# Reordering the gate of a two-block model's second mixer: input read back during the scan, pooling projected first, the norm's factor moved into the output projection

## The edit

In the backward half of the scan, once the forward half has released `hT`, the DMA queue reads the hidden input back. The gate projects u first, then the z tiles, with one window mean and one pool product behind each of the first z tiles. Each z tile is squared right after its own product; the gain `g_ssd` is applied to the tile at once, and the norm's factor is not: the root of the mean square (`rms`) is found in the output projection, which multiplies the pooled tiles by it and the projected result by its reciprocal. The last tile's square and sum are made in the output projection too. The pieces of the projection are planned in the order that this needs. Lines removed in the gate are cut where they stand in the kernel above.

```diff
--- before.py
+++ after.py
@@ -1105,13 +1105,16 @@
     k.end()
-def output_phase(k, name, mix, first, halves, gate, keep, mod=None):
+def output_phase(k, name, mix, first, halves, gate, keep, mod=None, gated=None):
     nc = k.nc
     NM = MOD_P - CTX_P if mod is not None else 0
     with ExitStack() as mem:
         acc = mem.enter_context(nc.sbuf_tensor(f"{name}_acc", [P, 2, 512], F32))
         s_mm, s_sb, s_acc, s_sum, s_sq, s_ss, s_rt = (k.sem(f"{name}_{n}") for n in ("mm", "sb", "acc", "sum", "squares", "norm_sum", "root"))
+        if gated is not None:
+            gsq, rms = (mem.enter_context(nc.sbuf_tensor(f"{name}_{n}", [P, T], F32)) for n in ("gsq", "rms"))
+            s_gsq, s_gss, s_rms, s_pool = (k.sem(f"{name}_{n}") for n in ("gate_squares", "gate_sum", "gate_rms", "pool_scaled"))
         with nc.Block() as block:
             @block.sync
             def _(sp):
@@ -1140,10 +1143,15 @@
                             if u >= 4 and h == 0:
                                 pe.wait_ge(s_sb, u - 3)
                             for kk in range(KT):
+                                if gated is not None and h * KT + kk == XT:
+                                    pe.wait_ge(s_pool, POOL_G)
                                 last = nc.tensor.matmul(k.ps[m][:, :], w[:, kk, m * P:(m + 1) * P], mix[:, h * KT + kk, :],
                                                         start=h == 0 and kk == 0, stop=h == halves - 1 and kk == KT - 1)
                             if h == halves - 1:
                                 last.then_inc(s_mm, 1)
+                            if gated is not None and n == 0 and h == 0 and m == 0:
+                                pe.wait_ge(s_gsq, 1)
+                                nc.tensor.matmul(k.ps[6][:, :], k.c("ones"), gsq[:], start=False, stop=True).then_inc(s_gss, 1)
                             if h == halves - 1 and u >= 1:
                                 norm_sum(u - 1)
                             if 1 <= u <= NM:
@@ -1155,7 +1163,12 @@
             @block.scalar
             def _(act):
-                act.activation(k.warm[:], k.c("one"), ACT.Sqrt)
+                if gated is None:
+                    act.activation(k.warm[:], k.c("one"), ACT.Sqrt)
+                else:
+                    act.activation(gsq[:], gated, ACT.Square).then_inc(s_gsq, 1)
+                    act.wait_ge(s_gss, 1)
+                    act.activation(rms[:], k.ps[6][:, :], ACT.Sqrt, scale=1.0 / SSD_W, bias=k.c("eps")).then_inc(s_rms, 1)
                 for u in range(KT):
                     act.wait_ge(s_sb, u + 1)
                     act.activation(k.hT[:, u, :], k.xT[:, u, :], ACT.Square).then_inc(s_sq, 1)
@@ -1165,6 +1178,13 @@
             @block.vector
             def _(dve):
+                if gated is not None:
+                    dve.wait_ge(s_rms, 1)
+                    for g in range(POOL_G):
+                        dve.tensor_tensor(mix[:, XT + g, :], mix[:, XT + g, :], rms[:], ALU.mult).then_inc(s_pool, 1)
+                    dve.drain()
+                    dve.reciprocal(rms[:], rms[:])
+                    dve.drain()
                 for u in range(KT):
                     if u < NM:
                         w = k.piece(dve, mod + u)
@@ -1174,7 +1194,12 @@
                         dve.drain()
                         dve.tensor_copy(k.mark[:], k.c("one")).then_inc(k.used[k.slot[mod + u]], 1)
                     dve.wait_ge(s_mm, u + 1)
-                    dve.scalar_tensor_tensor(k.xT[:, u, :], k.ps[u % 4][:, :], gate(u), k.xT[:, u, :], ALU.mult, ALU.add).then_inc(s_sb, 1)
+                    if gated is None:
+                        dve.scalar_tensor_tensor(k.xT[:, u, :], k.ps[u % 4][:, :], gate(u), k.xT[:, u, :], ALU.mult, ALU.add).then_inc(s_sb, 1)
+                    else:
+                        dve.scalar_tensor_tensor(acc[:, u % 2, :], k.ps[u % 4][:, :], gate(u), rms[:], ALU.mult, ALU.mult)
+                        dve.drain()
+                        dve.tensor_tensor(k.xT[:, u, :], k.xT[:, u, :], acc[:, u % 2, :], ALU.add).then_inc(s_sb, 1)
                 if NM:
                     dve.wait_ge(s_sum, NM)
                     dve.tensor_tensor(k.mod2[:, 4 * CTX_P:, 0], k.ps[4][:, 4 * CTX_P:48], k.v("b_mod", 4 * CTX_P, 48), ALU.add)
@@ -2155,6 +2180,11 @@
         @block.sync
         def _(sp):
             k.send_pieces(sp, first + 2)
+
+            sp.wait_ge(s["pmm"], NF)
+            sp.wait_ge(s["ymm"], NF)
+            sp.dma_start(k.hT[:], k.a["spill_h"]).then_inc(s["h"], 16)
+            sp.wait_ge(s["h"], 16)
         @block.gpsimd
         def _(pool):
@@ -2349,103 +2379,109 @@
 def gate2_phase(k, t, first):
     nc = k.nc
     with ExitStack() as mem:
         sb = lambda n, s, d=F32: mem.enter_context(nc.sbuf_tensor(f"z_{n}", s, d))
-        zs, sq, r = sb("zs", [P, 2, T]), sb("sq", [P, 2, T]), sb("r", [P, T])
+        zs, sq = sb("zs", [P, 2, T]), sb("sq", [P, 2, T])
         ut, pw = sb("ut", [P, NT, T]), sb("pw", [P, POOL_G, P])
         pl = sb("pl", [P, 2, T])
-        names = ("h", "x", "pw", "mm", "silu", "y", "sq", "ss", "rt", "umm", "usb", "pmm", "psb", "omm", "osb")
+        names = ("x", "pw", "mm", "silu", "y", "sq", "ss", "umm", "usb", "pmm", "psb", "omm", "osb")
         s = {n: k.sem(f"z_{n}") for n in names}
         with nc.Block() as block:
             @block.sync
             def _(sp):
-                sp.dma_start(k.hT[:], k.a["spill_h"]).then_inc(s["h"], 16)
-                k.send_pieces(sp, first + 3)
+                sp.dma_start(pw[:], k.a["pool_w"]).then_inc(s["pw"], 16)
+                k.send_pieces(sp, first + 4)
                 sp.dma_start(k.xT[:], k.a["spill_x"]).then_inc(s["x"], 16)
...
                 k.send_pieces(sp, first + 4 + RING)
                 sp.wait_ge(s["x"], 16)
             @block.tensor
             def _(pe):
...
+                def window_means(g):
+                    if g >= 2:
+                        pe.wait_ge(s["psb"], g - 1)
+                    for i in range(NT):
+                        last = nc.tensor.matmul(k.ps[5 + 2 * (g % 2)][:, i * P:(i + 1) * P], ut[:, i, g * P:(g + 1) * P], k.c("pool", g * P, (g + 1) * P), start=True, stop=True)
+                    last.then_inc(s["pmm"], 1)
+                def pool_products(g):
+                    pe.wait_ge(s["psb"], g + 1)
+                    if g >= 2:
+                        pe.wait_ge(s["osb"], g - 1)
+                    nc.tensor.matmul(k.ps[3 + g % 2][:, :], pw[:, g, :], pl[:, g % 2, :], start=True, stop=True).then_inc(s["omm"], 1)
+                w = k.piece(pe, first)
+                for i in range(NT):
+                    if i >= 2:
+                        pe.wait_ge(s["usb"], i - 1)
+                    for kk in range(KT):
+                        last = nc.tensor.matmul(k.ps[3 + i % 2][:, :], k.hT[:, kk, i * P:(i + 1) * P], w[:, kk, :], start=kk == 0, stop=kk == KT - 1)
+                    last.then_inc(s["umm"], 1)
+                k.piece_done(first, bank=2)
                 for m in range(XT):
...
+                    w = k.piece(pe, first + 1 + m // 4)
                     if m >= 2:
                         pe.wait_ge(s["silu"], m - 1)
                     for kk in range(KT):
                         last = nc.tensor.matmul(k.ps[m % 2][:, :], w[:, kk, (m % 4) * P:(m % 4 + 1) * P], k.hT[:, kk, :], start=kk == 0, stop=kk == KT - 1)
                     last.then_inc(s["mm"], 1)
                     if m % 4 == 3:
...
+                        k.piece_done(first + 1 + m // 4, bank=2)
                     if m >= 1:
                         pe.wait_ge(s["sq"], m)
...
+                        nc.tensor.matmul(k.ps[6][:, :], k.c("ones"), sq[:, (m - 1) % 2, :], start=m == 1, stop=False).then_inc(s["ss"], 1)
+                    if m == 0:
+                        pe.wait_ge(s["usb"], NT)
+                        pe.wait_ge(s["pw"], 16)
+                    if m < POOL_G:
+                        window_means(m)
+                    if 1 <= m <= POOL_G:
+                        pool_products(m - 1)
             @block.scalar
             def _(act):
+                def squares(m):
+                    act.wait_ge(s["y"], m + 1)
+                    if m >= 2:
+                        act.wait_ge(s["ss"], m - 1)
+                    act.activation(sq[:, m % 2, :], t["zy"][:, m % 2, :], ACT.Square).then_inc(s["sq"], 1)
                 for m in range(XT):
                     act.wait_ge(s["mm"], m + 1)
                     if m >= 2:
                         act.wait_ge(s["y"], m - 1)
                     act.activation(zs[:, m % 2, :], k.ps[m % 2][:, :], ACT.Silu).then_inc(s["silu"], 1)
...
+                    if m < POOL_G:
+                        act.wait_ge(s["pmm"], m + 1)
+                        if m >= 2:
+                            act.wait_ge(s["omm"], m - 1)
+                        act.activation(pl[:, m % 2, :], k.ps[5 + 2 * (m % 2)][:, :], ACT.Copy).then_inc(s["psb"], 1)
```

(42 more changed lines are left out.)

## The computation

```python
def rmsnorm(h, w):
    hf = h.astype(jnp.float32)
    hf = hf * lax.rsqrt(jnp.mean(hf * hf, axis=-1, keepdims=True) + RMS_EPS)
    return (hf * w.astype(jnp.float32)).astype(h.dtype)

def pool_mixer(u, pool_w, pool_scale):
    n, wl, _ = u.shape
    ug = u.reshape(n, wl, POOL_GROUPS, POOL_GW)
    pooled = jnp.stack([centred_mean_minus_self(ug[:, :, g], w)
                        for g, w in enumerate(POOL_WINDOWS)], axis=2)
    y = jnp.einsum("nwgi,gio->nwgo", pooled, pool_w)
    return y.reshape(n, wl, POOL_W) * pool_scale

def mixer_out(y_ssd, z, y_pool, ssd_norm_w, w_out):
    y_ssd = rmsnorm(y_ssd * jax.nn.silu(z), ssd_norm_w)
    return jnp.concatenate([y_ssd, y_pool], axis=-1) @ w_out

        hx = modulate_2(rmsnorm(x, norm1_w[l]), sh1, sc1)
        p = hx @ w_in[l]
...
        u_pool = p[..., XBCDT_COLS + SSD_W:].reshape(b * rows, GRID_W, POOL_W)
        y_pool = pool_mixer(u_pool, pool_w[l], pool_scale[l]).reshape(b, L, POOL_W)
        x = x + g1 * mixer_out(y_x, p[..., XBCDT_COLS:XBCDT_COLS + SSD_W], y_pool,
                               ssd_norm_w[l], w_out[l])
```

## Where the time went without the edit

| | |
|---|---|
| median of three runs | 3081.45 us (3077.88 to 3094.13) |
| the profiled execution's own time | 3090.32 us |
| its span in the profile | 3088.7 us |
| TensorE busy | 2675.4 us (87%) |
| VectorE, ScalarE, GpSimd busy | 1142.9, 472.3, 372.2 us |
| mean granted TensorE clock | 0.918 |

### Its profile

The page is one execution under the profiler, slowest core; times in us unless marked ns, Lnnn a source line. Parts: engine busy times, 40 slices in busy tenths (PEclk is TensorE's granted clock), DMA queues, the critical chain, the costliest instruction groups (busy, mean ns, idle before and its releaser), DMA issues. The chain is left out here.

```text
span 3088.7 us, 30270 instructions
## 1 busy us (share of the span) xinstructions
PE 2675.4 (87%) x10734; PEld 1409.2 (46%) x10734; DVE 1142.9 (37%) x2161; ACT 472.3 (15%) x1035; POOL 372.2 (12%) x472
## 2 busy tenths in 40 slices
PE   6999798864888679989888964999999999999994
PEld 2446687532444345567533422344444444444442
DVE  3856564661111055538502042222222222222224
ACT  2212211020111021146110010000000000000002
POOL 0000242003111110018400002000000000000002
PEclk8996899887999879989999986999999999999996
DMA  6528101528999650020211009999999999999954
GB/s 274 217 104 279 45 1 34 211 84 313 380 383 383 245 204 30 1 82 1 113 55 55 0 2 358 414 399 408 405 406 406 394 399 406 408 405 407 395 232 145
DMA packets 117357, 732.45 MB, mean 237 GB/s; under 512 B 10900, under 2 KB 39828, under 8 KB 79316
## 3 DMA queue, kind: packets, MB, share of 16 engines
q1 hardware_dynamic: 94200, 655.42, 53.8%
q0 software_dynamic: 23072, 75.91, 6.7%
HBM read 663.40 MB, written 67.90 MB: 237 GB/s over the span
## 5 line engine op out<-in xcount | busy, mean ns | idle before, releaser
L1576 PE MATMUL bank<-ring,ex_xt 128*128 128x512 f32 x1232 | 555.0, 611 | 57.9 <-issue 35.9
L1576 PEld LDWEIGHTS bank<-ring,ex_xt 128*128 128x128 f32 x1232 | 239.8, 197 | 358.0 <-issue 356.5
L1585 PE MATMUL bank<-ring,ex_xt 128*64 128x512 f32 (+1 forms) x1792 | 315.8, 508 | 35.7 <-ACT ex_xt L1651 13.7
L1585 PEld LDWEIGHTS bank<-ring,ex_xt 128*64 128x64 f32 x1792 | 135.4, 138 | 200.6 <-issue 169.2
L1620 PE MATMUL bank<-ex_spare,ex_at 128*64 128x512 f32 x704 | 159.3, 596 | 0.0
L1609 PE MATMUL bank<-ex_spare,ex_at 128*128 128x512 f32 x344 | 154.6, 600 | 1.8 <-ACT ex_at L1670 1.8
L1665 ACT ACTIVATE ex_sg<-ex_hb 128x256 f32<-128x256 f32 x100 | 41.6, 416 | 700.1 <-DVE ex_hb L1707 700.1
L1937 PE MATMUL bank<-hT,ring 128*128 128x512 f32 x320 | 142.2, 598 | 3.9 <-ACT hT L1987 3.9
L1518 POOL DMA_DIRECT2D xs<-ex_yn x80 | 43.3, 541 | 783.3 <-DVE ex_yn L1720 778.9
L1705 DVE TENSOR_TENSOR ex_hb<-bank,ex_bw 128x512 f32<-128x512 f32 x68 | 47.0, 691 | 229.0 <-PE bank L1576 228.6
L1651 ACT ACTIVATE ex_xt<-bank 128x512 f32<-128x512 f32 x94 | 53.3, 596 | 479.7 <-PE bank L1557 479.7
(11 more groups left out here) (485 smaller groups left out, 3682.7 us busy)
## 6 DMA issues: line engine op xcount, KB each, us to landing
ring<-in_up SPq DMA_DIRECT2D x165, 2048.0 KB, 14.5
ex_spare<-in_down SPq DMA_DIRECT2D x49, 2048.0 KB, 14.9
hT<-in_down SPq DMA_DIRECT2D x17, 2048.0 KB, 18.1
ex_spare<-in_down SPq DMA_DIRECT2D x33, 1024.0 KB, 24.3
ring<-in_w_in SPq DMA_DIRECT2D x14, 2048.0 KB, 12.9
ring<-in_w_ada SPq DMA_DIRECT2D x12, 2048.0 KB, 8.2
ring<-in_w_mod SPq DMA_DIRECT2D x12, 2048.0 KB, 7.5
xs<-rn SPq DMA_DIRECT2D x1, 24320.0 KB, 74.2
```

Of the source, the lines that this page charges most:

```text
L1576: last = nc.tensor.matmul(k.ps[r][:, :], xt[:, kk * P:(kk + 1) * P], w[:, kk, :], **f)
L1585: last = nc.tensor.matmul(k.ps[r][o:o + HALF, 0:w.shape[-1]], xt[:, c:c + HALF], w, **f)
```

## Forecast, written ahead of the run

TensorE was taken as the bound: from the gate's start to the output projection, 127 us of work plus about 3.5 gives 130.5 instead of 167.6, 37 us less, other phases nearly even; forecast 3044 us, range 3034 to 3055.

## Timing with the edit

The kernel now needs 1.1% less time.

The changed kernel took 3052.52 us (median of four runs, 3048.83 to 3057.49) against 3086.71 us for the kernel before in the runs beside it (3077.88 to 3094.13): 34.2 us less, a ratio of 0.9891 with a 95% interval of 0.9857 to 0.9926. The profiled execution took 3050.8 us, with a span of 3049.2 us.

What follows compares the result with a forecast made beforehand.

Steps and rivals of the forecast that it cites:

- The wait for the input: Gate's start: TensorE waits from 1520.22 to 1528.24 for the input read back; reading it during the scan's backward half removes this.
- The squares: Gate's z tiles: squaring at once ends the wait behind the next Silu; a tile with its sum takes 7.7 us, not 9.2.
- The end of the gate: Before 1687.83: pooling and normalising tail, which left TensorE partly idle, move between the z tiles; no separate size given.
- The sum: Gate's start to output projection: TensorE's work 127 us plus about 3.5 for the end, 130.5 instead of 167.6.
- The last Silu, its VectorE passes and the barrier: Gate's end, after TensorE's 127 us: last Silu, two VectorE passes near 0.7 and the barrier take about 3.5 us.
- The slow start that the forecast left open: After the barrier: the new first tile may still start slowly; before, 12 matmuls took 7.75 us instead of 5.2.
- The output projection: It gains one sum (0.9 us) and one VectorE pass (0.7), may lose part of its slow start; these nearly cancel.
- The rival, a denser stream at half the clock: Whole new stretch at half clock: 127 us more, ending near 3170 us; given little, with slower at 0.01.

Runs made afterwards that it cites:

- a second series: The changed kernel run once more, unaltered, against the kernel before: 3040.74 us against 3085.75 (ratio 0.9857).

## Review

### Why the prediction was right

The main cause: TensorE had waited in the gate for things that other engines and the DMA queue did late, and these waits were taken away while its own work stayed the same (10734 matmuls, 2675.4 and then 2670.0 us busy). Its waits from the gate's start to the output projection were 34.1 us and are 5.0. Each row of this table adds one part of the change to the row above it, and the distance between the two is what that part is worth in the stretch from the gate's first instruction to the last sum of the output projection:

| step | stretch, us | worth, us |
|---|---|---|
| the kernel before | 287.7 | |
| square each tile at once | 271.1 | -16.6 |
| read the input during the scan | 263.5 | -7.6 |
| project the pooling first | 265.2 | +1.7 |
| norm's factor into the output projection | 250.7 | -14.5 |

Each row is one profile, and TensorE's first products in the gate took 1.9 to 3.1 us more in them than at full clock (0.2 in a second profile of the changed kernel). With this taken out the last two steps are +0.6 and -13.3 us.

- **The wait for the input, forecast at 8 us.** Right. TensorE began 8.02 us after the gate's first instruction and now begins after 0.04. Added to the kernel with the squares at once, the early read was worth 7.6 us; with the read put back into the changed kernel the stretch was 9.3 us longer, 1.3 of it a slower clock at the start. The scan lasts 141.6 us with or without it.
- **The squares, forecast to bring a z tile from 9.2 to 7.7 us.** Right: 7.72 us. Alone on the kernel before this saved 16.6 us of the stretch (0.7 of it in the output projection's first products), and the kernel took 3069.19 us instead of 3085.86. It is the largest single part, and it is an order of two instructions in ScalarE's queue: the Square of a tile was ready 1.3 us after its Silu began and stood behind the next tile's Silu, which needs TensorE's next 16 products; TensorE then waited for it with the sum, 12.9 us over 11 tiles, and a tile's period was 1.48 us longer. The Trainium skill, "TensorE: Matmul & The Clock Gate", section "Architectural detail: the array is 16× 32×32, not 1× 128×128", states that ScalarE's queue is strictly first in, first out. The trace agrees, with a Square that starts at 1553.91 us, right behind that Silu, though its input was written by 1545.54.
- **The end of the gate.** The size was right, the account loose. The forecast had the pooling and the norm's tail move between the z tiles together. The norm did not: its root and reciprocal now run on ScalarE and VectorE beside the first products of the output projection, which needs the root only at the 13th of its 16 k-tiles and the reciprocal at its first result (ready by 1662.09 us, first used at 1683.21), and its 12 scaled tiles are replaced by four (2.50 us) and by one more VectorE pass for each of the eight results. That is what pays: with the norm's chain put back into the gate VectorE worked alone for 11.4 us, TensorE stood for 13.1 us, and the stretch was 14.5 us longer. It pays wherever the pooling stands: with the pooling behind the z tiles the stretch was 263.5 us with the norm in the gate and 251.4 without. The pooling did move between the z tiles and gains nothing by that: put back behind them in the changed kernel it costs 0.7 us, and with the norm still in the gate the stretch was 1.7 us longer with the pooling first than behind, 1.1 of it a slower clock at the start. In the kernel before the pooling's products ran beside the norm's chain, and TensorE stood 5.5 us for that chain in between; moved away, they left the whole chain exposed.
- **The sum.** Work and barrier were added up, with TensorE at full clock: forecast 130.5 us from the gate's first instruction to the output projection's first product, measured 131.4 and 129.7 in two executions. The last Silu, its VectorE passes and the barrier took less than forecast (2.1 us behind the 0.86 of the last sum, instead of 3.5). The slow start that the forecast left open cost 1.9 us in the first (64 products in 29.40 us, 27.5 at full clock) and 0.2 in the second (27.70). That the first came within 1 us is in part luck: a start that the sum had left out made up for a barrier that it had put too high.
- **The output projection, forecast to come out even.** From its first product to its last sum it took 119.3 us instead of 120.1: the added sum and the longer tail are a little less than the slow start that went.
- **The rival, a denser stream at half the clock.** It was put near 3170 us and given little. It did not come: the 16 products of a z tile took 6.87 us to the start of the sum behind them, as they did at full clock before.
- **The time.** Forecast 3044 us, 37 less than the 3081.45 that the kernel before had shown; measured 3052.52, which is 8.5 more. Of this 5.3 us is the kernel before itself, at 3086.71 us in the runs beside it, and nearly all of the rest the smaller gain, 34.2 us. In a second series the gain was 45.0 us, while the stretch gave 37.0 and 38.7; the 95% intervals, 22.8 to 44.1 and 36.1 to 51.8 us less, both hold the forecast. The remainder is outside the stretch: the second profile's span was 46.5 us shorter than before's, 6.1 of it ahead of the gate and 1.7 behind the last sum, and the gate began anywhere between 1512.1 and 1525.1 us in the executions of eight profiles.

One other cure was not tried. In the kernel before, the root was ready at 1646.93 us, but the reciprocal stands in VectorE's program behind the four copies of u, and the last of these waits for TensorE's last u product; so the norm's 11.4 us began at 1667.45, when all of the u products that could have run beside it were done. It is the same fault of order as with the Square:

```profile
1646.04 20.76 PE L2391 MATMUL bank<-ring,hT 128*128 128x512 f32 x48
1646.24 0.69 ACT L2426 ACTIVATE z_r<-bank,cst 128x512 f32<-128x512 f32 x1 [6.77 <-PE bank L2395]
1666.84 0.69 DVE L2440 COPY z_ut<-bank 128x512 f32<-128x512 f32 x1 [6.18 <-PE bank L2391]
1667.45 3.34 DVE L2442 RECIPROCAL z_r<-z_r 128x512 f32<-128x512 f32 x1
1670.87 8.04 DVE L2445 SCALAR_TENSOR_TENSOR u_mix<-u_mix,vec,z_r 128x512 f32<-128x512 f32 x12
1679.72 2.05 PE L2408 MATMUL bank<-z_pl,z_pw 128*128 128x512 f32 x2 [5.50 <-DVE u_mix L2448]
```

No run moved the reciprocal and the 12 scaled tiles ahead of those copies. So it is shown that taking the norm's chain off the gate's end pays, but not that its factor had to go to the output projection for it.

### What to carry to other kernels

When an engine waits a little in every turn of a loop, look at what stands ahead of the awaited instruction in its own engine's queue before adding work to fill the gap: moving a Square ahead of a Silu that it did not need was worth 16.6 us, and moving the pooling's products in between gained nothing that the runs show. A factor that is the same for all features of a token can be taken from the input of a projection out to its output, where its root and reciprocal run beside the products instead of ahead of them; here that was worth 14.5 us, 13.3 at an equal clock. And before moving work away from a wait, look at what it was covering: with the norm's chain left at the gate's end and the pooling's products moved ahead of it, TensorE stood 13.1 us there instead of 5.5 us in the midst of those products.

### What was not expected of the hardware

TensorE's clock after a short pause was not the same from one execution to the next. Both of these stretches begin the same program's gate after 3.24 us without a matmul, at a granted clock of 1.00 before; the columns are the stretch, its length, busy time (and count) of PE, PEld, DVE, ACT and POOL, the granted clock, the share of the DMA engines and GB/s. The changed kernel's first profile, then its second:

```profile
1516.00:1521.00 5.00, 4.90 (x8) 2.13 (x9) 0.00 (x0) 1.28 (x1) 0.00 (x0) 0.66 0.77 269
```

```profile
1514.00:1519.00 5.00, 4.83 (x12) 2.23 (x13) 0.00 (x0) 1.28 (x1) 0.00 (x0) 1.00 0.78 264
```

One was granted 0.66 of the 2.4 GHz on average, partly the lower level of 1.2 GHz, and the other all of it. With the norm in the gate the pause ahead of the same products was 3.24 us too, the clock fell within it (0.78 over 1510 to 1512 us), the first 5 us were at 0.50, and 64 products took 30.57 us, against 29.40 and 27.70 in these two. After the 1.81 us pause at the output projection the clock stayed at 1.00. In the kernel before, the 5.5 us pause among the pooling's products was followed by some 13 us at about the lower level, the first products of the output projection among them:

```profile
1679.00:1684.00 5.00, 3.75 (x10) 2.46 (x10) 1.99 (x3) 0.49 (x1) 0.00 (x0) 0.50 0.00 0
1684.00:1688.00 4.00, 2.24 (x3) 0.70 (x4) 0.75 (x1) 0.30 (x2) 0.00 (x0) 0.50 0.00 0
1688.00:1693.00 5.00, 5.00 (x7) 2.13 (x8) 0.00 (x0) 0.01 (x1) 0.00 (x0) 0.54 0.01 3
```
